# PEER routing on one core: weights a half round later, selections spread among the dots, u and v rows gathered alternately, 18 selections moved to the dense stage

**Profiler page.** The page is one execution under the profiler, slowest core; times in us unless marked ns, Lnnn a source line. Parts: engine busy times, 40 slices in busy tenths (PEclk is TensorE's granted clock), DMA queues, the critical chain, the costliest instruction groups (busy, mean ns, idle before and its releaser), DMA issues. The chain is left out here.

```text
span 3871.5 us, 37652 instructions
## 1 busy us (share of the span) xinstructions
PE 3400.9 (88%) x12149; PEld 2009.7 (52%) x12149; DVE 2499.4 (65%) x5241; ACT 741.2 (19%) x1673; POOL 1473.9 (38%) x1296
## 2 busy tenths in 40 slices
PE   8999996959998558887878957699999999999995
PEld 3544474636666435555555546455555555555552
DVE  3210495561114599999999669677676677776677
ACT  0010483331111012121212267400000000000000
POOL 0000000000000256666667524365555555555554
PEclk9899997879998779999989976799999999999997
DMA  3010000021121679888889858999999999999995
GB/s 113 22 44 22 2 1 1 1 76 33 49 77 59 229 246 319 299 320 290 307 286 326 294 185 312 334 391 391 392 394 391 394 389 396 387 395 392 387 399 223
DMA packets 375444, 926.36 MB, mean 239 GB/s; under 512 B 29700, under 2 KB 163588, under 8 KB 375304
## 3 DMA queue, kind: packets, MB, share of 16 engines
q0 software_dynamic: 184320, 671.17, 46.3%
q1 hardware_dynamic: 190984, 253.43, 18.7%
HBM read 890.94 MB, written 33.55 MB: 239 GB/s over the span
## 5 line engine op out<-in xcount | busy, mean ns | idle before, releaser
L653 PE MATMUL experts_h_ps<-all_mix_t,experts_g_build 128*128 128x384 f32 x2048 | 684.1, 488 | 21.9 <-DMA experts_g_build<-gates_by_expert 21.9
L661 PE MATMUL experts_y_ps<-experts_g_build,experts_weighed_e 128*128 128x512 f32 x1536 | 680.2, 592 | 0.3 <-DVE experts_weighed_e L767 0.3
L164 POOL DMA_INDIRECT route_u_rows<-in_u,route_expert x256 | 302.5, 1182 | 842.0 <-DVE route_expert L322 709.1
L215 PE MATMUL route_y_ps<-route_v_rows,route_diag 128*128 128x512 f32 x1024 | 481.1, 629 | 119.5 <-DMA route_v_rows<-in_v,route_expert 119.5
L590 POOL DMA_INDIRECT experts_u_rows<-in_u,experts_expert_now x384 | 428.2, 1115 | 399.9 <-DVE experts_dots L773 285.3
L590 POOL DMA_INDIRECT experts_v_rows<-in_v,experts_expert_now x384 | 442.5, 1152 | 328.1 <-DVE experts_acc L782 227.7
L653 PEld LDWEIGHTS experts_h_ps<-all_mix_t,experts_g_build 128*128 128x128 f32 x2048 | 390.4, 191 | 322.1 <-issue 62.7
L773 DVE CUSTOM_DVE_ANT_0 experts_u_rows<-experts_u_rows,experts_x_mid 128x1024 f32<-128x1024 f32 x384 | 466.7, 1223 | 138.1 <-DMA experts_u_rows<-in_u,experts_expert_now 134.2
L782 DVE SCALAR_TENSOR_TENSOR experts_acc<-experts_v_rows,experts_weight,experts_acc 128x1024 f32<-128x1024 f32 x384 | 492.8, 1283 | 32.3 <-DMA experts_v_rows<-in_v,experts_expert_now 19.7
L661 PEld LDWEIGHTS experts_y_ps<-experts_g_build,experts_weighed_e 128*128 128x128 f32 x1536 | 291.8, 190 | 340.9 <-issue 306.1
L215 PEld LDWEIGHTS route_y_ps<-route_v_rows,route_diag 128*128 128x128 f32 x1024 | 204.0, 203 | 366.1 <-issue 365.9
(11 more groups left out here) (244 smaller groups left out, 3848.5 us busy)
## 6 DMA issues: line engine op xcount, KB each, us to landing
experts_g_build<-in_u_t SPq DMA_DIRECT2D x128, 512.0 KB, 7.0
experts_g_build<-in_v SPq DMA_DIRECT2D x128, 512.0 KB, 9.1
gates_by_expert<-experts_g_build SPq DMA_DIRECT2D x6, 4096.0 KB, 33.5
experts_g_build<-gates_by_expert SPq DMA_DIRECT2D x64, 384.0 KB, 8.2
proj_w<-in_w_in SPq DMA_DIRECT2D x6, 2048.0 KB, 7.6
merge_w_raw<-in_w_in SPq DMA_DIRECT2D x16, 512.0 KB, 5.7
route_w_q<-in_w_q SPq DMA_DIRECT2D x8, 1024.0 KB, 12.8
experts_u_rows<-in_u,experts_expert_now POOLq DMA_INDIRECT x384, 9.1
```

The source lines that it names most:

```text
L164: nc.gpsimd.indirect_dma_start(rows[:, :], None, table, bass.IndirectOffsetOnAxis(ap=routes["expert"][:, t, at:at + 1], axis=0)).then_inc( ...
L215: last = nc.tensor.matmul(y_ps[c][:, :], diag[:, s % DIAG_RING, :], v_rows[(n * TOPK + s) % V_RING][:, c * HALF:(c + 1) * HALF], start=(n ...
L653: last = nc.tensor.matmul(h_ps[e % 2][:, 0:N_DENSE], u_e(e, k), x1t[:, k, DENSE_START:SEQ], start=(k == 0), stop=(k == KT - 1))
L661: last = nc.tensor.matmul(y_ps[t][c][:, :], weighed_e[e % 2][:, t * P:(t + 1) * P], v_e(e, c), start=False, stop=final)
```

**Starting point.**

| | us |
|---|---|
| median of three runs | 3876.99 |
| the profiled execution's own time | 3873.34 |
| its span | 3871.5 |
| TensorE busy in the span | 3400.9 (88%) |
| VectorE busy in the span | 2499.4 (65%) |
| GpSimd busy in the span | 1473.9 (38%) |
| VectorE in the selections, from 1350 to 2300 us | 559.6, for 62 selections |
| VectorE in the routing stage's dots, same stretch | 306.7, for 247 dots |

**Computes.**

```python
def peer(x, w_q, sub_keys, u_tab, v_tab):          # x: 1 x 1024 x 1024
    q = (xt @ w_q).reshape(T, PEER_HEADS, 2, PEER_QDIM // 2)
    s = jnp.einsum('thpd,pnd->thpn', q, sub_keys)   # 2 x 128 scores per token and head
    sc, idx = lax.top_k(s, PEER_TOPK)               # 16 of 128, twice
    cand = (sc[:, :, 0, :, None] + sc[:, :, 1, None, :]).reshape(T, PEER_HEADS, -1)
    cand_idx = (idx[:, :, 0, :, None] * N_KEYS + idx[:, :, 1, None, :]).reshape(T, PEER_HEADS, -1)
    top_sc, top_pos = lax.top_k(cand, PEER_TOPK)    # 16 of 256
    experts = jnp.take_along_axis(cand_idx, top_pos, axis=-1)
    gates = jax.nn.softmax(top_sc, axis=-1)
    # per token: act = gelu(u_tab[experts] @ x), y = (gates * act) @ v_tab[experts]
```

**Modification.**

- 18 of the 24 selections of the middle tiles (heads 2 to 7) leave VectorE's program in the routing stage. TensorE still makes their scores there; ScalarE copies them to SBUF, and SyncE stores them to DRAM. In the dense stage SyncE loads them back, and VectorE makes each selection in three parts among the dots of a unit, one head ahead of its use. Those gates are now exponentiated by ScalarE in the dense stage.
- In the routing stage VectorE makes the weights of a round after the sixth dot of the next round, and its selections after dots 6 and 11 and at the end.
- GpSimd gathers one u row and one v row in turn, with the v rows 24 gathers behind.
- Loops over heads of SyncE and VectorE in the dense stage are unrolled.

The diff, cut to its core (the body of a selection moves unchanged into the class `TopK`, of whose methods `keys` is shown):

```diff
+EARLY_HEADS = 2
...
+class TopK:
+    def __init__(self, nc, st, iota):
+        self.nc, self.iota, self.chain = nc, iota, None
...
+    def keys(self, scores, scores_read, read):
+        v, chain, key_top, key_pos, rest = self.nc.vector, self.chain, self.key_top, self.key_pos, self.rest
+        for p in range(2):
+            last = v.max(key_top[:, p, 0:8], scores[:, p, :])
+        chain.step(last)
+        for p in range(2):
+            v.max_index(key_pos[:, p, 0:8], key_top[:, p, 0:8], scores[:, p, :])
+        for p in range(2):
+            last = v.match_replace(rest[:, p, :], key_top[:, p, 0:8], scores[:, p, :], NEG)
+        last.then_inc(scores_read, 1)
+        chain.engine.wait_ge(scores_read, read)
...
+    V_BEHIND = TOPK + TOPK // 2
...
+    late_bank = st.ps("late_ps", [P, 2, 2, N_KEYS])
+    late_ps = [late_bank[:, r, :, :] for r in range(2)]
...
     own = [(t, h) for t in range(FIRST_TILES) for h in range(PEER_HEADS)]
     dense = range(TILES - DENSE_TILES, TILES)
-    others = [(t, h) for t in (*dense, *range(FIRST_TILES, TILES - DENSE_TILES)) for h in range(PEER_HEADS)]
-    each = len(others) // len(own)
-    assert each * len(own) == len(others)
-    batches = [own[:1]] + [own[n + 1:n + 2] + others[each * n:each * (n + 1)] for n in range(len(own))]
+    mids = range(FIRST_TILES, TILES - DENSE_TILES)
+    others = [(t, h) for h in range(EARLY_HEADS) for t in mids] + [(t, h) for t in dense for h in range(PEER_HEADS)]
+    late = [(t, h) for h in range(EARLY_HEADS, PEER_HEADS) for t in mids]
+    batches = [own[:1]]
+    ahead, behind = list(others), list(late)
+    for n in range(len(own)):
+        few = n % 8 == 5
+        batches.append(own[n + 1:n + 2] + ahead[:2 - few] + behind[:1 + few])
+        ahead, behind = ahead[2 - few:], behind[1 + few:]
+    assert not ahead and not behind
     order = [head for batch in batches for head in batch]
     place = {head: r for r, head in enumerate(order)}
+    rank = {head: r for r, head in enumerate(head for head in order if head not in late)}
+    late_rank = {head: r for r, head in enumerate(head for head in order if head in late)}
+    assert list(late_rank) == late
...
+            for j in range(len(late)):
+                sp.wait_ge(late_copied, j + 1)
+                sp.dma_start(dram["scores"][j, :, :], late_copy[j % 2][:, :, :].rearrange("p a b -> p (a b)")).then_inc(late_stored[j % 2], 16)
...
-            def gather_u(n):
-                pool.wait_ge(routed, place[own[n]] + 1)
-                for s in range(TOPK):
-                    at_least(pool, u_read, n * TOPK + s - U_RING + 1)
-                    gather(n, s, u_rows[(n * TOPK + s) % U_RING], u_in[(n * TOPK + s) % U_RING], dram["u"])
-            gather_u(0)
-            for n in range(len(own)):
-                if n + 1 < len(own):
-                    gather_u(n + 1)
-                for s in range(TOPK):
-                    at_least(pool, v_summed, n * TOPK + s - V_RING + 1)
-                    gather(n, s, v_rows[(n * TOPK + s) % V_RING], v_in[(n * TOPK + s) % V_RING], dram["v"])
+            for i in range(len(own) * TOPK + V_BEHIND):
+                if i < len(own) * TOPK:
+                    n, s = divmod(i, TOPK)
+                    if s == 0:
+                        pool.wait_ge(routed, rank[own[n]] + 1)
+                    at_least(pool, u_read, i - U_RING + 1)
+                    gather(n, s, u_rows[i % U_RING], u_in[i % U_RING], dram["u"])
+                if i >= V_BEHIND:
+                    j = i - V_BEHIND
+                    at_least(pool, v_summed, j - V_RING + 1)
+                    gather(j // TOPK, j % TOPK, v_rows[j % V_RING], v_in[j % V_RING], dram["v"])
...
-                at_least(pe, scores_read, r - SCORE_RING + 1)
+                if head in late:
+                    j = late_rank[head]
+                    at_least(pe, late_copied, j - 1)
+                    scores = late_ps[j % 2]
+                else:
+                    j = rank[head]
+                    at_least(pe, scores_read, j - SCORE_RING + 1)
+                    scores = score_ps[j % SCORE_RING]
                 for p in range(2):
-                    last = nc.tensor.matmul(score_ps[r % SCORE_RING][:, p, :], q_t[:, p, :], keys_t[:, p, :],
-                                            start=True, stop=True)
-                last.then_inc(scored, 1)
+                    last = nc.tensor.matmul(scores[:, p, :], q_t[:, p, :], keys_t[:, p, :], start=True, stop=True)
+                last.then_inc(late_scored if head in late else scored, 1)
...
+                if head in late:
+                    j = late_rank[head]
+                    act.wait_ge(late_scored, j + 1)
+                    at_least(act, late_stored[j % 2], j // 2 * 16)
+                    nc.scalar.activation(late_copy[j % 2][:, :, :], late_ps[j % 2], ACT.Copy).then_inc(late_copied, 1)
...
-                heads = batches[n + 1]
+                heads = [head for head in batches[n + 1] if head not in late]
                 for s in range(TOPK):
                     dve.wait_ge(u_in[(n * TOPK + s) % U_RING], (n * TOPK + s) // U_RING * 16 + 16)
                     v.tensor_tensor_reduce(out=u_rows[(n * TOPK + s) % U_RING][:, :], in0=u_rows[(n * TOPK + s) % U_RING][:, :], in1=x_tile[:, t, :],
                                            scale=1.0, scalar=0.0, op0=ALU.mult, op1=ALU.add,
                                            accum_out=dots[:, g, s:s + 1]).then_inc(u_read, 1)
-                    if s == TOPK // 2 - 1:
-                        topk(heads[0])
-                topk(heads[1])
+                    if s == 5 and n == PEER_HEADS + 1:
+                        take_sums(0)
+                    if s == 5 and n > 0:
+                        weigh(n - 1)
+                    if s in (5, 10):
+                        topk(heads[s // 5 - 1])
                 for head in heads[2:]:
                     topk(head)
-                if n == PEER_HEADS:
-                    take_sums(0)
-                weigh(n)
-                if n == PEER_HEADS + 1:
+                if n == PEER_HEADS + 2:
                     take_statistics(0)
-                if n == PEER_HEADS + 2:
+                if n == PEER_HEADS + 4:
                     finish(0)
-            view = routes["top"][:, FIRST_TILES:TILES, :].rearrange("p t (h s) -> p (t h) s", s=TOPK)
-            sums = sum_all[:, FIRST_TILES:TILES, :].rearrange("p t h -> p (t h)")
-            over = [P, (TILES - FIRST_TILES) * PEER_HEADS, TOPK]
+            weigh(len(own) - 1)
...
+            def load_scores(h, m):
+                at_least(sp, scores_read, (h - EARLY_HEADS - 1) * MID_TILES + m + 1)
+                sp.dma_start(score_now[m][:, :, :].rearrange("p a b -> p (a b)"),
+                             dram["scores"][(h - EARLY_HEADS) * MID_TILES + m, :, :]).then_inc(scores_in[m], 16)
+            for m in range(MID_TILES):
+                load_scores(EARLY_HEADS, m)
...
-            with sp.Fori(1, PEER_HEADS) as h:
+            for h in range(1, PEER_HEADS):
                 for e in range(PER_ROUND):
                     load(h, e)
+                    if e in (0, 1, 7) and EARLY_HEADS < h + 1 < PEER_HEADS:
+                        load_scores(h + 1, (0, 1, 7).index(e))
...
+            def exponentials(h):
+                act.wait_ge(lessened, (h + 1) * MID_TILES)
+                at_least(act, weighed, h * MID_TILES)
+                for m in range(MID_TILES):
+                    nc.scalar.activation(gate_e[:, m, :], routes["top"][:, FIRST_TILES + m, bass.ds(h * TOPK, TOPK)], ACT.Exp,
+                                         accum_out=gate_z[:, m:m + 1]).then_inc(gated, 1)
...
+            def lessen(h, m):
+                top = top_of(h, m)
+                v.tensor_scalar(top, top, top[:, 0:1], None, ALU.subtract).then_inc(lessened, 1)
+            def topk_keys(h, m):
+                n = (h - EARLY_HEADS) * MID_TILES + m
+                dve.wait_ge(scores_in[m], 16 * (h - EARLY_HEADS + 1))
+                top_k.keys(score_now[m], scores_read, n + 1)
...
+            def topk_decode(h, m):
+                chain.step(top_k.decode(routes["expert"][:, FIRST_TILES + m, h * TOPK:(h + 1) * TOPK]))
+                lessen(h, m)
...
+                dve.wait_ge(gated, n + 1)
+                chain.step(v.reciprocal(gate_r[:, m:m + 1], gate_z[:, m:m + 1]))
                 dve.wait_ge(gelu_ready, n + 1)
-                v.tensor_tensor(weight[:, m, :], gelu_mid[:, m, :], gate_now[:, m, :], ALU.mult).then_inc(weighed, 1)
+                v.scalar_tensor_tensor(weight[:, m, :], gelu_mid[:, m, :], gate_r[:, m:m + 1], gate_e[:, m, :],
+                                       ALU.mult, ALU.mult).then_inc(weighed, 1)
...
                     def beside(i, m=m):
                         if i % every == every // 2 and i // every < each:
                             weigh_e(h, m * each + i // every)
+                        topk_beside(h + 1, m, i, every)
```

(131 more changed lines are left out.)

4 lines of the change are left out of this document (3 added, 1 removed).

**Predicted.** The prediction took VectorE to bound the routing stage, with DMA, GpSimd and VectorE's remainder as close next limits. From 3877 us it subtracted 95 for that stage and added 10 for the dense stage: about 3792 us, range 3750 to 3842.

**Outcome.** Change in run time: -3.1%.

The changed kernel takes 3752.25 us (median of three runs, 3749.46 to 3761.87) against 3876.99 us before: a ratio of 0.969 with a 95% interval of 0.9674 to 0.9707, or 125 us less. The profiled execution after is the slowest of its three (3761.87 us, span 3760.1), so the two spans differ by 111.4 us, not 125.

A forecast was written before the change was run, and what follows sets the result against it.

The forecast's parts named there:

- VectorE sets the pace of the routing stage: Routing stage: VectorE bounds it, busy 94.86 of 100 us and later 96.56, against 86 to 87 for TensorE.
- So the change takes 162 us off the path: Routing stage: 18 selections of about 9.0 us leave VectorE's path of about 870 us; not all comes back.
- The new stage by its next limits: Routing stage: DMA 741 us, GpSimd some 705, VectorE about 710, tail about 35; stage 780 instead of 870, gaining 90 to 100.
- Ten microseconds for the dense stage: Dense stage: VectorE's idle time hides most of the moved selections; 10 us charged for late weighings and score transfers.
- The route to the other side: Dense stage: selections delay weighings, TensorE pays about 6 us for each of 18; 3890 us; chance of slower by over 0.2%: 0.07.
- The spread selections: Routing stage: spreading the selections, with alternating u and v gathers, should steady the transfers; no size of its own.

**Why the prediction was right, and where its steps missed.**

**The main cause.** 18 selections of 9.0 us left VectorE's program in the routing stage, and the u and v rows were gathered in turn; only both together free the stage. With the selections moved and everything else as before the kernel took 3864.3 us against 3877.4; with the new order alone it took 3845.7; with the selections moved and the gathers alternating, the weights and the selections at their old places, it took 3751.9, which is all of the change's 3752.25. Before the change two limits lay at the same place. One was VectorE's own program, busy 92 to 97 of 100 us. The other was a ring of waits: VectorE's weights of a round need a gelu that ScalarE makes behind the 16 diagonal matrices of the round before; these go no more than four ahead of TensorE's sums, the sums need v rows, and GpSimd gathered those in a block of 16 behind 16 u rows, whose buffers VectorE's dots free. Moving the selections took the first away, the alternation the second. In the profile that shows as GpSimd's waits for other engines: 152.6 us in 800 us before, 19.9 us in 700 us after, for about the same number of gathers (464 and 462).

**The forecast and the sum.** It said 3792 us, 3750 to 3842; the median is 3752.25, inside but 40 us below and at the edge. The direction was right, and so were two thirds of the size (85 of 125 us). Part of that is luck: the mechanism that the sum priced, work leaving VectorE, gave 13 us by itself, and the rest came because the same change also held the alternation, which had no term in the sum.

**VectorE sets the pace of the routing stage.** Half right. VectorE waited only 15 us for others in 800 us before the change, and with the new order and all selections left in the stage it stayed busy 96 us of 100, with 32 us gained. But it was not the only one at the pace. The round's gelu came 54.6 us after the last one in the median, before the change as well as with the selections moved and nothing else changed, where VectorE was busy only 70 to 86 of 100 us; the stage, from the first u row to the last sum, took 916.0 and 912.6 us. The ring set the same pace as VectorE's program.

**So the change takes 162 us off the path.** This step missed. Moving the selections alone gained 13 us, not most of 162: VectorE got 131 us of waits for the gelu in their place. The prediction looked for the next limit in the sums of each engine's work and didn't follow who waits for whom in a round. It gave the alternation a sentence without a price ("should steady the transfers"); on top of the moved selections it is worth 112 us with the old weights (3864.3 to 3751.9) and 61 us with the new ones (3813.0 to 3752.25).

**The new stage by its next limits.** The stage was put at 780 us in place of 870, a gain of 90 to 100; by first gather and last sum it went from 916.0 to 805.3 us, a gain of 111. The three limits named were DMA at 741 us, GpSimd at 705 and VectorE at 710. DMA is none of them: with half the bytes per gather the stage took 806.2 us. By its waits (19.9 us for others in 700) GpSimd is the one, though no run made its gathers alone cheaper, and its term was too small: it issued a gather in 1.19 + 0.27 us, not in 1.15 + 0.24, or some 750 us for 512, as gathers run long beside VectorE's dots (shown below). The prediction also counted the stage before as 870 us (1345 to 2215), which leaves out its first gathers and its last sums; both ends of the subtraction were too short, by 46 and by 25 us, and so the gain came out near the measured one. That nearness is luck too.

**Ten microseconds for the dense stage.** Over-charged. From the first copy of expert numbers to the end the stage took 1622.6 us before, 1617.9 us with the new order but no selections there, and 1618.5 to 1621.4 us in the six kernels with the 18 selections in it (1618.5 in the changed one). So the 18 selections cost 0.6 to 3.5 us, hardly more than these kernels differ from each other. Their time came out of VectorE's idle time, as its waits from 2500 to 3700 us after show; before, the wait for the gelu ahead of a weighing was 217.1 us in the same part of the work, from 2600 to 3800 us, and now it is 32.1. The first line is of the kernel before, the others are of the kernel after:

```profile
DVE experts_weighed_e L767 <- ACT experts_g_build L714: 217.1, 101, 3.3
```
```profile
DVE experts_acc L885 <- DMA experts_v_rows<-in_v,experts_expert_now: 57.6, 57, 4.0
...
DVE experts_weighed_e L870 <- ACT experts_g_build L786: 32.1, 17, 3.1
```

The stage is 1 to 5 us shorter than before with and without the selections; whether one of the other edits brings that (the unrolled loops or the gates' exponentials) was not tried.

**The route to the other side**, in which VectorE's selections delay the weighings and TensorE pays 6 us for each, didn't come: TensorE is busy 799.83 of 800 us in the middle of the dense stage.

**The spread selections** were taken for a help to the transfers. With the weights made half a round later they are worth 51 us while the gathers come in blocks, as VectorE then doesn't wait for the gelu, and nothing (3751.9 against 3752.25) once the gathers alternate.

**What to carry to other kernels.**

When an engine is 95% busy, taking work off it gains only up to the next limit, and that limit can be a ring of waits that no engine's busy time shows, even one that already runs at the same pace. Follow one round through all engines in program order before pricing the move: ask which instruction of the relieved engine waits for a result that lies, over two or three other engines, behind its own earlier output. Where one engine feeds two consumers from small rings, feed them in turn rather than in blocks longer than the rings.

**What the runs showed of the hardware.**

A gather of 128 rows by GpSimd takes either 0.94 us or up to 1.99 us, plus 0.30 us before the next one, whatever it moves: with rows of 2 KB in place of 4 KB the mean was 1.21 us against 1.19. What goes with the long ones is what VectorE does meanwhile. Worked out from the timelines of the kernel after, from 1400 to 2090 us, each gather laid over VectorE's instructions (shares of the gathers' time; what is left of it VectorE idles):

| gather | count | VectorE in dots | VectorE in other work |
|---|---|---|---|
| 0.93 to 1.0 us | 297 | 6% | 74% |
| 1.0 to 1.9 us | 79 | 57% | 41% |
| 1.9 us and more | 80 | 89% | 11% |

With a quarter of the dots left out there were 40 gathers of 1.9 us and more in the same stretch, not 80. The Trainium skill, on its page "SBUF — State Buffer" (section "Who interferes with whom"), says that a VectorE instruction with two SBUF inputs contends with a GpSimd instruction that reads SBUF, through a port that only one of them holds at a time. The trace agrees. A dot reads both its operands from SBUF, and the gathers beside dots take up to 1.99 us where the others take 0.94. Sorted by what VectorE ran when a gather began, all 159 gathers of 1.0 us and more began beside an instruction with two tiles of SBUF as inputs: 117 (of 126) beside a dot, and 42 (of 60) beside a shorter one, as the selections' multiplication of 0.42 us, where the mean is 1.14 us. The 270 others, with VectorE idle or in a maximum, a search or anything else, all took 0.93 to 0.95 us. The long gathers are there with half the bytes, too.

The other point is TensorE's clock. In the routing stage before, the granted clock was 0.90 to 0.95 of full speed on average over 100 us, so mostly at 2.4 GHz and for a part at the lower level of 1.2, with 15 waits for v rows of up to 33.6 us; after, it is 1.00, with waits of 2.1 us at most, and the matmuls of the sums take 597 ns on average in place of 629. With the move alone, where TensorE waits up to 11.3 us, it is 0.90 to 0.96; with the new order alone 0.98 to 1.00. In these kernels the clock follows the order of the gathers (0.97 to 1.00 wherever they alternate, up to 2100 us, and 0.90 to 0.98 in blocks), and it can't be most of the gain: at 0.98 to 1.00 the kernel with the new order alone still took 3845.7 us. How much of the last 61 us, from blocks to alternation with the selections moved, the clock gives was not separated.
